# A hybrid attention layer on eight cores: the sample cache is loaded in both layouts, and eleven projection tiles are loaded inside the attention stage

**Profiler page.** How to read it: one execution, slowest core, us unless ns; L and a number is a source line. 1 busy time by engine, 2 the same in 40 slices (tenths; PEclk the granted TensorE clock), 3 DMA queues, 4 the chain that set the end, 5 groups by cost and what they waited for, 6 DMA issues and landing times.

```text
span 2454.7 us, 36823 instructions; the slowest of 8 cores (2432.0 to 2454.7 us)
## 1 busy us (share of the span) xinstructions
PE 2162.1 (88%) x13920; PEld 1074.0 (44%) x14151; DVE 689.0 (28%) x1501; ACT 638.3 (26%) x1271; POOL 134.5 (5%) x253
## 2 busy tenths in 40 slices
PE   4979999898777787769789999999999999997599
PEld 2634444444333343424344444444444444443244
DVE  3733333445444434420263100100100000001443
ACT  3624444223344443322341000001000111011221
POOL 2000000000000000010000000000000000000000
PEclk9989999898899888889999999999999999998799
DMA  9840012714122222138583544333412333336821
GB/s 170 166 91 18 18 18 43 157 28 73 20 49 40 49 40 40 30 58 145 133 225 76 87 76 78 70 69 69 70 34 48 56 57 62 71 71 116 189 97 70
DMA packets 69772, 189.00 MB, mean 77 GB/s; under 512 B 11855, under 2 KB 18528, under 8 KB 68576
## 3 DMA queue, kind: packets, MB, share of 16 engines
q0 software_dynamic: 38320, 138.54, 33.2%
q1 hardware_dynamic: 31280, 48.08, 6.2%
HBM read 299.81 MB, written 25.31 MB: 132 GB/s over the span
## 4 chain that ended last, share of the span: by engine, by line
PE 79%; DMA 7%; DVE 6%; issue 4%; ACT 3%; POOL 0%; SPq 0%; DVEq 0%; ACTq 0%; POOLq 0%
PE ps L1728 26%; PE ps L1747 12%; PE ps L565 8%; PE ps L1704 4%; PE ps L1772 4%; DMA arena<-h_dram 3%; PE ps L1072 2%; DVE arena L1488 2%; PE ps L1276 2%; PE ps L1291 2%; DMA arena<-x_t 2%; PE ps L331 2%; PE ps L1299 2%; PE ps L1337 2%; PE ps L1274 1%
## 5 line engine op out<-in xcount | busy, mean ns | idle before, releaser
L1728 PE MATMUL ps<-arena 128*128 128x512 bf16 (+1 forms) x4147 | 645.8, 316 | 5.3 <-DVE arena L1903 1.2
L1728 PEld LDWEIGHTS ps<-arena 128*128 128x128 bf16 x4224 | 316.3, 98 | 333.4 <-issue 1.6
L1747 PE MATMUL ps<-arena 128*128 128x512 bf16 (+1 forms) x2080 | 331.3, 318 | 25.7 <-ACT arena L1808 23.8
L1747 PEld LDWEIGHTS ps<-arena 128*128 128x128 bf16 x2112 | 161.4, 99 | 167.6 <-issue 2.2
L565 PE MATMUL ps<-arena 128*128 128x512 bf16 (+1 forms) x935 | 218.7, 385 | 7.0 <-ACT arena L760 3.4
L1912 DVE TENSOR_TENSOR arena<-arena,ps 128x512 bf16<-128x512 f32 (+1 forms) x132 | 66.1, 529 | 544.6 <-ACT arena L1835 544.6
L1835 ACT ACTIVATE arena<-ps 128x512 f32<-128x512 f32 (+1 forms) x132 | 62.4, 472 | 563.6 <-PE ps L1728 563.5
L1875 DVE SCALAR_TENSOR_TENSOR arena<-arena 128x512 f32<-128x512 f32 (+1 forms) x64 | 48.9, 778 | 454.5 <-ACT arena L1783 454.5
L1805 ACT COPY arena<-ps 128x512 f32<-128x512 f32 (+1 forms) x96 | 44.2, 460 | 404.7 <-PE ps L1747 294.0
L1772 PE MATMUL ps<-arena 128*128 128x512 bf16 (+1 forms) x753 | 130.3, 327 | 19.2 <-DVE arena L1940 18.1
L565 PEld LDWEIGHTS ps<-arena 128*128 128x128 bf16 (+1 forms) x960 | 92.6, 100 | 117.2 <-issue 17.8
(11 more groups left out here) (232 smaller groups left out, 2138.4 us busy)
## 6 DMA issues: line engine op xcount, KB each, us to landing
arena<-w_gu_t POOLq DMA_DIRECT2D x88, 512.0 KB, 7.4
arena<-c_all POOLq DMA_DIRECT2D x32, 576.0 KB, 5.4
arena<-w_down_t POOLq DMA_DIRECT2D x32, 512.0 KB, 6.5
arena<-x_t POOLq DMA_DIRECT2D x16, 512.0 KB, 44.7
arena<-w_out_t POOLq DMA_DIRECT2D x16, 512.0 KB, 30.4
arena<-w_pg_t POOLq DMA_DIRECT2D x16, 512.0 KB, 21.7
y_outT<-arena SPq DMA_DIRECT2D x32, 256.0 KB, 2.0
arena<-w_down_t POOLq DMA_DIRECT2D x16, 384.0 KB, 7.8
```

What stands on the lines that cost most here:

```text
L1728: i = e.matmul(ps, lhsT=slot(place[t])[:, k, :], rhs=fT[:, k, COL[c]], start=k == 0 and (x == 0 or c != "R"), stop=k == 15, skip_group_che ...
L1747: i = e.matmul(PS[ix % 5][:, 0:WID[c]], lhsT=slot(place[t])[:, k % 16, :], rhs=act[:, k, :], start=k == 0, stop=k == 43, skip_group_check= ...
```

**Old kernel.**

| | us |
|---|---|
| median of 3 runs | 2459.31 (2457.75 to 2518.79) |
| the profiled execution | 2456.2 |
| its span on the slowest core | 2454.7 |
| attention on that core | about 590 to 1077 |
| output projection | 1092 to 1255 |

**Reference program.**

```
s = einsum('bqhc,bkc->bhqk', q_lat, ckv) + einsum('bqhr,bkr->bhqk', q_rope, kr)
p = softmax(s * MLA_SCALE)
o_lat = einsum('bhqk,bkc->bqhc', p, ckv)
```

**Modification.** The host lays the latent cache out twice: `c_tok` with tokens on partitions, as before without the rotary part, and `c_ft` with features on partitions; `c_rt` holds the rotary keys, features on 64 partitions. Per chunk three DMAs take the place of one: 512 KB, 64 KB and 512 KB as written to SBUF, against 576 KB. The "T" transposes and their copies are gone, and the fifth scores matmul takes the 64 rotary rows by itself. The matmul that had moved the sample's rotary queries to the upper rows (L1375) is gone with its copy. `ctok_r` has four buffers, `cT_r` and `krT_r` three each. The slots of the weight ring are numbered anew, so that `w_out` tiles 0 to 4 can be loaded once the last chunk has been asked for, and 5 to 10 once head 6 has been done; tiles 11 to 15 stay where they were. TensorE's `after_stage` becomes waits on the exponentials, the sample outputs and the first 15 `finish` results, and on the sixteenth ahead of the second item of `WSEQ`.

```diff
@@ c_pool
             for c in range(32):
-                if c >= 5:
-                    e.wait_ge(s_pvs, g_of(c - 5) + 1)
-                src = c_all[c // 8].rearrange("(p r) n -> p r n", r=32)[:, c % 8 * 4:c % 8 * 4 + 4, :]
-                e.dma_start(out=ctok_r[c % 5], in_=src).then_inc(s_ct[c % 5], 16)
+                if c == 0:
+                    e.wait_ge(s_qlat, 4)
+                if c >= 3:
+                    e.wait_ge(s_ssc, g_of(c - 3) + 1)
+                e.dma_start(out=cT_r[c % 3], in_=c_ft[c].rearrange("p (k t) -> p k t", k=4)).then_inc(s_cT[c % 3], 16)
+                e.dma_start(out=krT_r[c % 3][0:64, :], in_=c_rt[c]).then_inc(s_cT[c % 3], 16)
+                if c >= 4:
+                    e.wait_ge(s_pvs, g_of(c - 4) + 1)
+                e.dma_start(out=ctok_r[c % 4], in_=c_tok[c].rearrange("p (r n) -> p r n", r=4)).then_inc(s_ct[c % 4], 16)
+            for d in range(11):
+                if d == 5:
+                    e.wait_ge(s_pv, SETS.index((13, 15)) + 1)
+                e.dma_start(out=A.at(D_RING + W_SLOT[d] * 4096, (16, 128), BF16),
+                            in_=w_out_t[d].rearrange("p (k c) -> p k c", c=128)).then_inc(s_wl[W_SLOT[d]], 16)
@@ c_pe, sample_step
-                if x < NG and x % 9:
-                    c = chunk_of(x)
-                    e.wait_ge(s_ct[c % 5], 16 * (c // 5 + 1))
-                    ct = ctok_r[c % 5]
-                    for kb in range(4):
-                        trans(("T", x, kb), [(128, c5 * 128) for c5 in range(5)],
-                              [ct[:, kb, min(c5 * 128, 448):min(c5 * 128, 448) + 128] for c5 in range(5)])
...
-                        for c in range(5):
-                            i = e.matmul(PS[v % 3], lhsT=q_s[:, c, q, :], rhs=cT_r[g % 2][:, c, :], start=c == 0, stop=c == 4,
-                                         skip_group_check=True)
-                        i.then_inc(s_ssc, 1)
+                        c = chunk_of(g)
+                        e.wait_ge(s_cT[c % 3], 32 * (c // 3 + 1))
+                        for k in range(4):
+                            e.matmul(PS[v % 3], lhsT=q_s[:, k, q, :], rhs=cT_r[c % 3][:, k, :], start=k == 0, stop=False,
+                                     skip_group_check=True)
+                        e.matmul(PS[v % 3], lhsT=q_m[0:64, q, :], rhs=krT_r[c % 3][0:64, :], start=False, stop=True,
+                                 skip_group_check=True).then_inc(s_ssc, 1)
...
+                        c = chunk_of(g)
+                        e.wait_ge(s_ct[c % 4], 16 * (c // 4 + 1))
@@ c_pe
-            e.matmul(PS[7], lhsT=cbv("shift64", 64), rhs=q_ropeT[0:64, 0:8, 1024:1088], start=True, stop=True,
-                     skip_group_check=True).then_inc(s_qlat, 1)
@@ trans_of_step
             us = [u_at[("PT", x - 2)]] if 0 <= x - 2 < NG else []
-            us += [u_at[("OT", (x - 11) // 9)]] if x >= 11 and (x - 11) % 9 == 0 else []
-            return us + ([u_at[("T", x, kb)] for kb in range(4)] if x < NG and x % 9 else [])
+            return us + ([u_at[("OT", (x - 11) // 9)]] if x >= 11 and (x - 11) % 9 == 0 else [])
@@ d_pool
             after_stage(e, 1)
-            for d in range(16):
-                w_load(t_wo(d), slot(d), w_out_t[d].rearrange("p (k c) -> p k c", c=128))
+            for d in range(11, 16):
+                w_load(t_wo(d), slot(place[t_wo(d)]), w_out_t[d].rearrange("p (k c) -> p k c", c=128))
@@ d_pe
-            after_stage(e, 1)
+            e.wait_ge(s_exp, NS)
+            e.wait_ge(s_uvA, 4)
+            e.wait_ge(s_fin, 15)
             for ix, (d, c) in enumerate(WSEQ):
                 if c == "A":
-                    e.wait_ge(s_wl[d], 16 * nth[t_wo(d)])
+                    e.wait_ge(s_wl[place[d]], 16 * nth[t_wo(d)])
+                if ix == 1:
+                    e.wait_ge(s_fin, 16)
```

More of the change, by code:

```diff
@@ L124, in build_program @@
     p_ownT = din("p_ownT", [256, NOWN])
-    c_all = din("c_all", [4, 4096, 576])
+    c_tok = din("c_tok", [32, 128, 2048])
+    c_ft = din("c_ft", [32, 128, 2048])
+    c_rt = din("c_rt", [32, 64, 512])
     st_in = din("st_in", [4, 4, 128, 256])
@@ L1149, in q_dve @@
                                 op=ALU.add).then_inc(s_qr, 1)
+        q_end = wk_at + 34816
         A.top = XT0
@@ L1156, in build_program @@
         V_r = A.ring(2, (16, 128), BF16)
[L1157 to L1161, removed]
+        ctok_r = A.ring(4, (4, 512), BF16)
+        ct_at = A.top
+        cT_r = A.ring(3, (4, 512), BF16)
+        WUKT = A.at(ct_at, (8, 512), BF16)
+        assert A.top <= D_RING - 1024
+        krT_r = [A.at(D_RING - 1024, (512,), BF16), A.at(q_end, (512,), BF16)]
+        A.top = D_RING + 14 * 4096
+        krT_r.append(A.alloc((512,), BF16))
         P_r = A.ring(4, (512,), BF16)
         rl = A.alloc((512,), F32)
-        q_s = A.alloc((5, 4, 128), BF16)
+        q_s = A.alloc((4, 4, 128), BF16)
         q_m = A.alloc((4, 128), BF16)
@@ L1208, in build_program @@
                     tr_use.append(("OT", (x - 11) // 9))
-                if x < NG and x % 9:
-                    tr_use += [("T", x, kb) for kb in range(4)]
         v_at = {k: v for v, k in enumerate(ring_use)}
@@ L1350, in sample_step @@
                     else:
+                        c = chunk_of(g)
+                        e.wait_ge(s_ct[c % 4], 16 * (c // 4 + 1))
                         for kb in range(4):
                             i = e.matmul(PS[7], lhsT=pTs_r[g % 2][:, kb * 128:(kb + 1) * 128],
-                                         rhs=ctok_r[chunk_of(g) % 5][:, kb, 0:512], start=kb == 0, stop=kb == 3,
+                                         rhs=ctok_r[c % 4][:, kb, :], start=kb == 0, stop=kb == 3,
                                          skip_group_check=True)
@@ L1399, in trans_out @@
             bank = PSB[5 + u % 2]
-            if k[0] == "T":
-                return cT_r[k[1] % 2][:, :, k[2] * 128:(k[2] + 1) * 128], bank[:, 0:640].rearrange("p (a b) -> p a b", b=128)
             if k[0] == "OT":
@@ L1450, in sample_step @@
                            in_=PS[7][:, 0:128].rearrange("p (a b) -> p a b", b=16)).then_inc(s_uvA, 1)
-            for c in range(5):
+            for c in range(4):
                 e.wait_ge(s_qlat, c + 1)
@@ L1595, in build_program @@
         KQ = [16, 16, 12]
-        place = [t % 16 for t in range(104)] + [t % 7 for t in range(48)]
+        place = [W_SLOT[t % 16] for t in range(104)] + [t % 7 for t in range(48)]
         before = [max([u for u in range(t) if place[u] == place[t]], default=-1) for t in range(152)]
@@ L1703, in d_pe @@
                 for k in range(16):
-                    i = e.matmul(PS[ix % 5][:, 0:WID[c]], lhsT=slot(d)[:, k, :], rhs=mixT[:, k, COL[c]], start=k == 0,
+                    i = e.matmul(PS[ix % 5][:, 0:WID[c]], lhsT=slot(place[d])[:, k, :], rhs=mixT[:, k, COL[c]], start=k == 0,
                                  stop=k == 15, skip_group_check=True)
@@ L2037, in _prep_inputs @@
                                           psm[4 * c:4 * c + 4].reshape(64, 256)], axis=0).T)
-        m["c_all"] = f32(np.concatenate([cck[4 * c:4 * c + 4], ckr[4 * c:4 * c + 4]], axis=2))
+        past = cck[4 * c:4 * c + 4].reshape(4, 128, 8, 4, 512).transpose(0, 2, 1, 3, 4)
+        m["c_tok"] = f32(past.reshape(32, 128, 2048))
+        m["c_ft"] = f32(past.reshape(32, 128, 4, 4, 128).transpose(0, 4, 3, 2, 1).reshape(32, 128, 2048))
+        rot = ckr[4 * c:4 * c + 4].reshape(4, 128, 8, 4, 64).transpose(0, 2, 4, 3, 1)
+        m["c_rt"] = f32(rot.reshape(32, 64, 512))
         m["st_in"] = f32(stg[4 * c:4 * c + 4])
```

12 lines of the change are left out of this document (5 added, 7 removed).

**Outcome.** The kernel now needs 3.9% less time.

The changed kernel takes 2361.3 us (median of four, 2359.9 to 2366.8); the forecast was 2355 with a range of 2333 to 2392. Against the kernel before, the ratio is 0.961 with a 95% interval of 0.958 to 0.964. (Times and ratios here leave out executions in which the cores of a die ran slower at a lower clock.) The profiled execution took 2360.4 us, 95.8 less than the one before.

What follows compares the result with a forecast made beforehand. Attention was taken as bound by TensorE's order of work and the answers it waits for, transposes largest. From 2456.2 us, minus 85.6 in attention and 16.3 in the handover gave 2354.3, put down as 2355, range 2333 to 2392.

Steps and rivals of the forecast that it cites:

- item 1: Attention: transposes and the idle time before them go, minus 148.0 us; plus 8.1 for those staying, plus 3.5 for overlap.
- item 4: Attention's scores: the rotary product with 64 rows costs 0.20 us more for each of 32 chunks, plus 6.4 us.
- item 2: Values product behind a finish: the wait moves there, for VectorE's copy, with seven new such steps, plus 27.4 us.
- item 3: Six steps with the copy on ScalarE: TensorE waits at L1291 for `mixT`, six times 2.5 us, plus 15.0.
- The ring wait: Behind the `mixT` wait: the ring's third use waits for its exponential, taken as 0.9 us, between nothing and 1.6.
- item 5: Groups 0: steps with 16-column scores no longer cover ScalarE's or VectorE's copy, four times some 0.5 us, plus 2.0.
- item 6: Half clock behind attention's finishes: taken as no change, with bounds of 9 us less to 19 us more.
- Handover: Attention to output projection: early `w_out` tiles and TensorE going on without the barrier, minus 16.3 us.
- B: Handover keeps its hole: early tiles queue behind loads or a wait, first matmul waits some 15 us; 2371 us, chance 0.06.
- C: Chunk loading becomes attention's pace, waiting at L1337: 2506 us, chance 0.03; another 0.03 that loads eat half the gain.
- D: Clock falls to 13/16 as attention is denser on all cores, 69 us more: 2424 us, chance 0.03.
- Rival A: The finish takes over as attention's bound, with its waits and the clock at their upper ends: about 2391 us, chance 0.13.

Runs made afterwards that it cites:

- transposes back: Changed kernel with 16 latent transposes per chunk made on chip again and copied out of PSUM, feature-major latents not loaded: 2447.7 us, ratio 0.996.
- unused matmuls: Changed kernel with 14 unused 512-column matmuls before the wait for VectorE's copy in six steps: 2343.2 and 2347.6 us, ratio 0.954.
- transposes alone: Changed kernel with 20 more transposes per chunk, no copy behind them, result unused: 2357.5 and 2362.1 us.
- copies on ScalarE: Changed kernel with the copies of transposed probabilities given to ScalarE in all fourteen steps behind a finish: 2349.6 and 2353.6 us.
- copies ahead of the finish: Changed kernel with those copies, in all fourteen steps behind a finish, given to VectorE ahead of its finish, reciprocal kept: 2359.0 us, ratio 0.961.

**Why the prediction was right, and where it was not.**

- **Transposes (item 1).** As predicted, L1314 has no idle time. It has 144 recorded matmuls; their busy time is 14.4 us and not the 8 I named as a sign, since a busy time counts the overlapping ends. The step costs 2.37 us, predicted 2.36 (which is item 4 too). The kernel with the transposes back returned the whole effect.
- **The wait that moves (item 2).** It moved to the eight steps named. Predicted 31.3 us in them with step 9; measured 22.0 at L1363 and 4.9 more at the two steps of a group 0 (L1357), 26.9 together.
- **The finish itself (item 3).** Predicted 15.0, measured 10.4: 8.2 + 6.1 at L1306, less the 3.9 of step 0 that had been there. The ring wait that I put in at 0.9 is nearly absent (0.3 us in all at L1289), and the copy of the next head's values (L1489, 6.1 us in three), which I had not seen, is half of the item. That this item came near is luck: a wait I had put in is not there, and one I had not seen is.
- **Groups 0 (item 5).** 2.0 predicted; L1438 has 5.0 in four waits, of which 1.25 is step 37, which waited 0.93 before.
- **Clock (item 6).** No change was right: 107 us at 1.2 GHz before (0.89 of 487) and 105 after (0.87 of 403). But no change of the clock is not no cost, and here the step of the prediction failed. Before, part of the time at 1.2 GHz fell on transposes and waits that item 1 takes away; now it falls on work that stays. Worked out from the granted clock and TensorE's instructions, as medians over the cores: attention has 107 us at 1.2 GHz in both kernels, but matmuls other than transposes fill 68 us of them before and 92 after. Half of these 24 us, 12 us, is a term of the sum that I put at nothing. The half clock is also dearer than the 1.3 to 2.6 us for each finish that the item reckons with: the unused matmuls took back 17.6 us and the unused transposes the whole of their own cost. The Trainium skill's rule that I weighed there (TensorE: Matmul & The Clock Gate, Part 4: PE-mode transpose: transposes don't count as work for the clock) is contradicted here: with 640 more transposes the granted clock of attention is 0.96 in place of 0.87.
- **Handover.** -16.3 predicted, -14.0 measured. The path is the predicted one, three sizes were off. My 22.5 us of before came from one core (median 21.4). The first item starts 0.8 us behind the last matmul of attention, where I had 0.1. It ran at 1.2 GHz in part, so 6.6 us pass from its start to the eighth of the second, against 6.1 worked out; by then the last finish is done, and the 0.9 us wait that I named does not appear. In four of the experiments (transposes alone, unused matmuls, copies on ScalarE, copies ahead of the finish) the whole is 6.3 to 6.4 us, close to the 6.2 that I had.
- **Loads.** Nothing waits for them, as predicted. The lead of 30 us was an average over steps that are not evenly spaced, and it says nothing of the pace that the queue can keep: with the feature-major chunk loaded twice, one load behind the other, the program takes 17 us more. Rivals B and C are not seen: no wait for a tile at the first matmul, none for a chunk. Nor is D: the feed-forward part still has a clock of 1.00 on all cores.
- **Sum.** -101.9 predicted, -95.8 measured: 3.3 too much in attention, 2.3 in the handover, and the other 0.5 I take for scatter of the stages before and after. That attention came so near is luck in part: items 2, 3 and 5 came out 7 us better than predicted, and the clock's 12 us stood against them.
- **Small slips.** All fourteen finishes at 2.6 us would add 18 us to item 6, not 19. By its own terms the chance of a result within 2% is 0.045 and not 0.06.

Rival A's price was not reached, but it named the right instruction: with the transposes gone, most of the waits left are for VectorE's finish or what stands behind it. Shortening it, with the copies ahead of it, was worth 66 us more.

**What to carry to other kernels.**

Where one engine copies for TensorE behind its own long instruction, look for everything that TensorE needs from behind that instruction. Here moving one copy ahead of it gave 2 us, since the copy made VectorE wait and so delayed the rest; giving the long part to another engine gave 47, and then the same move gave 19 more. A wait of TensorE of some 4 us cost its length and 1.7 to 2.9 us of half clock behind it. When a change takes work away that had run at half clock, count which work the half clock falls on afterwards. Loading a second layout in place of transposing on chip paid here because its bytes fit under the stage; compare the pace at which the queue can load with the pace of use, and not the lead alone.

**What the hardware showed.**

- Work without use can be free or better: 640 transposes (35 us at full clock) in attention cost nothing (402.3 for 404.0 us, clock 0.96 for 0.87), and 84 matmuls in six waits took 17.6 us off it (clock 0.94).
- A logarithm and an exponential on ScalarE over 128x512 take 0.59 and 0.63 us, VectorE's reciprocal 3.35 us; with the stage's other exponentials they needed one table load, as the changed kernel has without them.
- Three times the traffic of the DMA engines during attention (34 to 104 GB/s in the stretch) left VectorE's reciprocal at 3354 ns and ScalarE's exponential of 128x512 at 595 ns, as they were.
